# Output gates and compressed scores moved around the last mLSTM head, and a last norm turned by transposes

## The diff under test

In the middle of the program the order of steps changes. The output gates `mo` 0 and 1 no longer stand ahead of the third and fourth mLSTM head; `mB` 2 follows `mB` 1 and `ak` 1 directly. Before `mB` 3 now stand `mo` 0 and the first two compressed scores; the end of head 3 (ScalarE's copies) is a step of its own (`mE`); `mo` 1 stands behind the first selected scores and ahead of `mfac`, and `mo` 2, `mo` 3 and `mg` move one or two places later among the sparse units. At the end of the program, the products with the gains' diagonal become transposes; the gains come from a new input of 128x1024 (`frow`) and are multiplied in by VectorE, which also takes over the evictions that ScalarE did there, while ScalarE does the scaling that VectorE did.

```diff
--- before.py
+++ after.py
@@ -222,14 +222,14 @@
         if i == 11:
             out.append(("cmp2",))
     out += [("mA",)]
-    for h, x in enumerate([("ak", 0), ("ak", 1), ("mo", 0), ("mo", 1)]):
-        out += [("F", *x), ("mB", h), x]
+    out += [("F", "ak", 0), ("mB", 0), ("ak", 0), ("F", "ak", 1), ("mB", 1), ("ak", 1), ("mB", 2)]
 
     seq = [u for i in range(NT) for u in [(i, 0, "c"), (i, 1, "c")] + [(i, f, b) for f in range(2) for b in "sw"]]
     nsa = pipeline("n", seq, [x for x in seq if x[1:] == (1, "w")])
 
-    out += nsa[:2] + [("mfac",)] + nsa[2:7] + [("mo", 2)]
-    between = {0: [("mg", 0)], 1: [("mo", 3)], 2: [("mg", 1)], 3: [("mg", 2)], 4: [("mg", 3)]}
+    out += [("F", "mo", 0)] + [("F", *x) for x in nsa[:2]] + [("mB", 3)] + nsa[:2] + [("mo", 0)] + nsa[3:7]
+    out += [("mE",), nsa[2], ("F", "mo", 1), ("mfac",), ("mo", 1)]
+    between = {0: [("mo", 2)], 1: [("mg", 0)], 2: [("mo", 3), ("mg", 1)], 3: [("mg", 2)], 4: [("mg", 3)]}
     between |= {i: [("wo", 0, m)] for m, i in enumerate((7, 8, 10, 13, 16, 19, 22))}
     out += filled(nsa[7:], "n", seq, between) + [("wo", 0, KD - 1)]
     for m in range(KD):
@@ -662,7 +662,7 @@
         fg = [ar(26 + b, SEQ) for b in range(2)]
         fsl = [ar(24 + b, SEQ) for b in range(2)]
         res = ar(0, KD, SEQ)
-        wdiag = ar(30, KD, P)
+        frow = ar(30, D)
 
         block = ctx.enter_context(nc.Block())
 
@@ -859,11 +859,6 @@
                     act.wait_ge(*at("h", 4, KD - 1))
                     act.dma_start(cmpbf, ins["cmpb"]).then_inc(*done("cmp_in_dma", inc=16))
                     act.dma_start(sel[0:4, :, :], ins["sel"]).then_inc(*done("cmp_in_dma", ("cmpb",), inc=16))
-                if step == ("turn", 0):
-                    for t in range(NT):
-                        act.wait_ge(*at("mm", "fin", t, 0))
-                        nc.scalar.activation(res[:, 2 * t, :], ps(("fin", t, 0))[:, :], ACT.Copy)\
-                            .then_inc(*done("final_act", ("turned", t), ("free", "fin", t, 0)))
                 if step == ("tail", 0):
                     square(7, KD - 2)
                 if k == "tail":
@@ -888,9 +883,9 @@
                             final_root(1)
                         if t % 2 == 0:
                             act.wait_ge(*at("rinv", t // 2))
-                        act.wait_ge(*at("mm", "fin", t, 1))
-                        nc.scalar.activation(res[:, 2 * t + 1, :], ps(("fin", t, 1))[:, :], ACT.Identity, scale=nrm[:, 1, t:t + 1])\
-                            .then_inc(*done("final_act", ("result", 2 * t + 1)))
+                        act.wait_ge(*at("turned", t))
+                        nc.scalar.activation(res[:, 2 * t, :], res[:, 2 * t, :], ACT.Identity, scale=nrm[:, 1, t:t + 1])\
+                            .then_inc(*done("final_act", ("result", 2 * t)))
                 if k == "norm" and a[0] < 7:
 
                     link(nc.scalar.activation(tiny[:, :], eps[:, :], ACT.Sqrt))
@@ -1010,10 +1005,8 @@
                         act.wait_ge(*at("ynf", g, m))
                         nc.scalar.activation(xgh[:, m, :], xs[g % 2][:, m, :], ACT.Copy).then_inc(*done("ynhi", ("ynhi", g, m)))
                 if k == "psp" and a[0] == 2:
-                    for m in range(KD):
-                        last = nc.scalar.activation(wdiag[:, m, :], ident, ACT.Identity,
-                                                    scale=vec[:, V_NORM["final"] + m:V_NORM["final"] + m + 1])
-                    last.then_inc(*done("final_act", ("wdiag",)))
+                    act.wait_ge(*at("mm", "wo", 1, KD - 1))
+                    act.dma_start(frow, ins["frow"]).then_inc(*done("frow_in", ("frow",), inc=16))
                 if k == "pp":
                     i, m = a
                     act.wait_ge(*at("mm", *step))
@@ -1179,8 +1172,10 @@
 
                         act.wait_ge(*at("mm", "KQ", h_, NT - 1))
                         act.dma_start(alibi[:, 0:4, :], ins["alibi"][:, 0:4, :]).then_inc(*done("xin1_alibi", ("alibi", 0), inc=16))
+                if k == "mE" or (k == "mB" and a[0] < M_HEADS - 1):
+                    h_ = M_HEADS - 1 if k == "mE" else a[0]
                     act.wait_ge(*at("numden", h_, NT - 1))
-                    if h_ == M_HEADS - 1:
+                    if k == "mE":
 
                         act.dma_start(alibi[:, 4:8, :], ins["alibi"][:, 4:8, :]).then_inc(*done("alibi_in1", ("alibi", 1), inc=16))
 
@@ -1346,12 +1341,11 @@
                     if m < KD - 1:
                         pe.wait_ge(*at("h", 7, m))
                     for t in tokens:
-                        last = mm(ps(("fin", t, half))[:, tok(m - 4 * half)], h[:, m, tok(t)], wdiag[:, m, :], start=True, stop=True)
+                        last = nc.tensor.transpose(ps(("fin", t, half))[:, tok(m - 4 * half)], h[:, m, tok(t)], ident)
                         if m in (3, KD - 1):
                             last.then_inc(*done("mm", ("mm", "fin", t, half)))
 
                 if k == "turn":
-                    pe.wait_ge(*at("wdiag"))
                     for t in range(NT):
                         open_bank(("fin", t, a[0]))
                     for m in ((0, 1, 2, 3), (4, 5, 6))[a[0]]:
@@ -1835,9 +1829,9 @@
                             dve.wait_ge(*at("rms", 7, t // 2))
                             nc.vector.reciprocal(nrm[:, 1, t:t + 2], nrm[:, 0, t:t + 2]).then_inc(*done("final_dve", ("rinv", t // 2)))
                             dve.wait_ge(*at("rinv", t // 2))
-                        dve.wait_ge(*at("turned", t))
-                        nc.vector.tensor_scalar(res[:, 2 * t, :], res[:, 2 * t, :], nrm[:, 1, t:t + 1], None, ALU.mult)\
-                            .then_inc(*done("final_dve", ("result", 2 * t)))
+                        dve.wait_ge(*at("mm", "fin", t, 1))
+                        nc.vector.scalar_tensor_tensor(res[:, 2 * t + 1, :], ps(("fin", t, 1))[:, :], nrm[:, 1, t:t + 1], frow[:, SEQ:D],
+                                                       ALU.mult, ALU.mult).then_inc(*done("final_dve", ("result", 2 * t + 1)))
                 if k == "he":
                     name, m = a
                     hi, lo = (xgh, xgl) if name in ("kv", "ln1") else (hnh, hnl)
@@ -2033,6 +2027,12 @@
                         dve.wait_ge(*at("hadd", k, a[0] - 1, m))
                     nc.vector.tensor_tensor(h[:, m, :], h[:, m, :], ps(step)[:, :], ALU.add)\
                         .then_inc(*done("h", ("h", ver, m), ("free", *step)))
+                if step == ("turn", 0):
+                    dve.wait_ge(*at("frow"))
+                    for t in range(NT):
+                        dve.wait_ge(*at("mm", "fin", t, 0))
+                        nc.vector.tensor_tensor(res[:, 2 * t, :], ps(("fin", t, 0))[:, :], frow[:, 0:SEQ], ALU.mult)\
+                            .then_inc(*done("final_dve", ("turned", t), ("free", "fin", t, 0)))
                 if k == "tail":
                     m, c = KD - 1, slice(256 * a[0], 256 * a[0] + 256)
                     gb = gsig[m % 2][:, c]
@@ -2553,6 +2553,7 @@
     row = np.concatenate([f["ssm_dt_bias"][0], f["ssm_a_log"][0], qw, qw[half:], qw[:half], kw, kw[half:], kw[:half],
                           f["attn_sinks"][0], inv_freq])
     res["rowb"] = np.broadcast_to(row, (P, NR))
+    res["frow"] = np.broadcast_to(f["final_g_2"], (P, D))
     res["w2c"] = np.stack([f["cmp_k_w2_2"][0], f["cmp_v_w2_2"][0]], 1)
     pe = np.stack([f["cmp_pos_k_2"][0].T, f["cmp_pos_v_2"][0].T], 1)
     res["peT"] = np.concatenate([pe, pe], 0)
```

## The computation

```python
def second_block(...):                                  # cut to what matters
    h = rms_norm_2(x, ln1_g)
    z = h @ w_in                                        # mq, mk, mv, mo (output gates), aq, ak..., ag
    hm = mlstm(mq, mk, mv, mi + b_i, mf + b_f)          # four heads of 128
    hm = rms_norm_2(hm, mlstm_norm_g)
    m_out = hm * sigmoid(mo)
    a_out = nsa(aq, akc, avc, aks, avs, akw, avw, ag, ...)
    x = x + concatenate([m_out, a_out]) @ w_out
    x = x + conv_ffn(rms_norm_2(x, ln2_g), w_up, conv_w, conv_b, w_down)
    x = x + sigmoid(rms_norm_2(x, ple_norm_g) @ w_ple_gate) * (p @ w_ple_proj)
    return rms_norm_2(x, final_g)
```

## The kernel as it stood

| | before |
|---|---|
| median of 3 runs | 1419.25 us |
| profiled execution, its time / its span | 1417.13 / 1415.0 us |
| mean granted TensorE clock | 0.995 |
| TensorE busy (products) | 1376.1 us, 97% of the span |
| VectorE, ScalarE, GpSimd busy | 836.4, 661.4, 527.2 us |
| chain that ended last | TensorE 88%, VectorE 5%, ScalarE 3%, issue 2% |

### Profiler output for the unedited kernel

One profiled execution on the slowest core, in us unless ns is written; L12 is line 12 of the kernel. 1 busy time (PEld: TensorE's weight loads), 2 busy tenths in 40 slices (PEclk: granted clock), 3 DMA queues, 4 the chain that ended last, 5 costly groups with the idle time before them and its releaser, 6 DMA issues.

```text
span 1415.0 us, 18159 instructions
## 1 busy us (share of the span) xinstructions
PE 1376.1 (97%) x6776; PEld 1088.3 (77%) x6776; DVE 836.4 (59%) x1453; ACT 661.4 (47%) x1126; POOL 527.2 (37%) x259
## 2 busy tenths in 40 slices
PE   9999999999999999989999999999999999999998
PEld 6777878777778878856888887775677888888887
DVE  5576464757557764675576514367756654544755
ACT  6654634635455443585555412344555323232553
POOL 2553553635320034455100434124353555555200
PEclk9999999999999999999999999999999999999999
DMA  5322323222123223211334333130012323333331
GB/s 187 90 75 60 90 60 88 77 60 75 62 88 90 91 89 90 75 49 43 89 90 119 90 119 119 31 104 30 16 30 81 99 91 103 91 103 91 118 89 60
DMA packets 33078, 116.82 MB, mean 83 GB/s; under 512 B 3932, under 2 KB 4316, under 8 KB 32736
## 3 DMA queue, kind: packets, MB, share of 16 engines
q1 hardware_dynamic: 31976, 111.85, 26.2%
q10 hardware_dynamic: 1016, 3.81, 0.8%
HBM read 113.55 MB, written 2.10 MB: 82 GB/s over the span
## 4 chain that ended last, share of the span: by engine, by line
PE 88%; DVE 5%; ACT 3%; issue 2%; POOL 1%; DMA 1%; ACTq 0%; DVEq 0%
PE bank L1272 84%; PE bank L1730 1%; PE bank L1573 1%; ACT wsh L846 1%; DMA h<-in_xT 1%; POOL wsl L698 1%; DVE arena L1888 0%; PE bank L1445 0%; POOL arena L756 0%; PE bank L1480 0%; ACT arena L1208 0%; DVE arena L2260 0%; ACT arena L928 0%; DVE arena L1968 0%; POOL arena L779 0%
## 5 line engine op out<-in xcount | busy, mean ns | idle before, releaser
L698 POOL TENSOR_TENSOR wsl<-ring,wsh 128x1024 fp32r<-128x1024 f32 x144 | 349.6, 2429 | 569.0 <-ACT wsh L846 568.9
L846 ACT ACTIVATE wsh<-ring 128x1024 fp32r<-128x1024 f32 x199 | 210.6, 1058 | 493.3 <-PE bank L1272 470.8
L1272 PE MATMUL bank<-parts1h,wsh 128*128 128x512 f32 (+1 forms) x736 | 293.2, 398 | 8.2 <-DVE parts1l L1811 2.1
L1272 PE MATMUL bank<-parts0h,wsh 128*128 128x512 f32 x704 | 282.9, 402 | 3.7 <-issue 1.3
L1272 PE MATMUL bank<-parts1l,wsh 128*128 128x512 f32 (+1 forms) x736 | 286.3, 389 | 0.0
L1272 PE MATMUL bank<-parts1h,wsl 128*128 128x512 f32 (+1 forms) x736 | 286.2, 389 | 0.0
L1272 PE MATMUL bank<-parts0h,wsl 128*128 128x512 f32 x704 | 275.0, 391 | 0.0
L1272 PE MATMUL bank<-parts0l,wsh 128*128 128x512 f32 x704 | 274.7, 390 | 0.0
L1272 PEld LDWEIGHTS bank<-parts1h,wsh 128*128 128x128 f32 x736 | 138.9, 189 | 44.3 <-issue 4.3
L1272 PEld LDWEIGHTS bank<-parts0h,wsh 128*128 128x128 f32 x704 | 132.6, 188 | 38.4 <-issue 6.8
L1272 PEld LDWEIGHTS bank<-parts1h,wsl 128*128 128x128 f32 x736 | 138.9, 189 | 29.0
(11 more groups left out here) (313 smaller groups left out, 1823.1 us busy)
## 6 DMA issues: line engine op xcount, KB each, us to landing
ring<-in_wstream SPq DMA_DIRECT2D x206, 512.0 KB, 3.6
arena<-in_alibi ACTq DMA_DIRECT2D x2, 1024.0 KB, 5.1
outT<-arena SPq DMA_DIRECT2D x8, 256.0 KB, 2.6
h<-in_xT SPq DMA_DIRECT2D x2, 256.0 KB, 5.8
h<-in_xT ACTq DMA_DIRECT2D x2, 256.0 KB, 6.3
h<-in_xT SPq DMA_DIRECT2D x1, 512.0 KB, 8.5
h<-in_xT ACTq DMA_DIRECT2D x1, 512.0 KB, 9.3
arena<-in_cmpb ACTq DMA_DIRECT2D x1, 496.0 KB
```

The source lines that it names most:

```text
L698: return nc.gpsimd.tensor_tensor(dst, src, hi.bitcast(F32), ALU.subtract)
L846: nc.scalar.activation(wsh[n % NSET][:, :], src, ACT.Copy).then_inc(*done("high", ("high", L)))
L1272: return nc.tensor.matmul(*args, **kw)
```

## Expected

The prediction took TensorE as the limit where the change acts: 5.5 us won at the gates less 5.1 given back gains 0.4 us, the end 2.1, so 2.5 us in all: about 1417.0 us, range 1413.5 to 1421.0.

## On the chip

About level: a run takes 0.23% more time than it did.

The changed kernel takes 1423.39 us (median of 20 runs, 1420.19 to 1425.35); the kernel before takes 1419.1 us over as many runs beside it. The ratio is 1.0023, 95% interval 1.0015 to 1.0031: slower by about 3.3 us (2.1 to 4.4). The profiled execution has a span of 1419.3 us at a mean granted clock of 0.991.

The account below looks back on a forecast made before the run.

Parts of the forecast that it names:

- The cost of taking the gate away: Ahead of the third mLSTM head: TensorE waits some 3.3 us, plus 1.8 us at half clock; 5.1 us given back.
- The gain at the third and fourth gate: Output gates three and four: losses of 1.7, 1.9 and 1.9 us were expected to go, 5.5 us in all.
- the hole goes: Between the third and fourth gates: TensorE's idle 1.9 us, waiting for the first head's scaling, was expected to vanish.
- The last norm: End of the program: transposes instead of products with the diagonal save 1.1 and 1.0 us, together 2.1 us.
- sixteen transposes: Last norm: at 0.165 us each instead of 0.23 us for a product, sixteen save 1.1 us.
- the fourteen that hold back the last sums: Last norm: the fourteen turns in 3.37 us, ahead of the last sums, save 1.0 us as transposes.
- strongest way to the other side: Third head wholly at half clock, some 5 us more, about 1422 us; chance of a slower kernel 0.17.

## Afterwards

### Why the prediction was wrong: a price that was right, and a gain that did not come

The forecast was about 1417.0 us, 2.5 us faster; the change makes the kernel 3.3 us slower (ratio 1.0023, 1.0015 to 1.0031; median 1423.39 us, above the range of 1413.5 to 1421.0). The main cause is that the third mLSTM head now stands directly behind the second: TensorE, which sets the end, waits 3.27 us there for VectorE and then runs at half clock, and the head takes 12.18 us; together with the gate of 5.6 us that used to fill the gap, 17.8 us are spent where the kernel before spent 12.8 (905.68 to 918.52 us), 5.0 us more. This move made alone in the kernel before costs 5.7 us (3.5 to 7.8) and shows the same window of 12.18 us; the changed kernel with only one weight split moved from VectorE to GpSimd loses the wait and the half clock, needs 7.18 us for the head, and takes 1416.68 us, by the ratios 5.8 us less than the changed kernel.

**The cost of taking the gate away: right.** For the gate taken from ahead of the third head the prediction counted 3.3 us of waiting and 1.8 us of half clock; they were 3.27 and 1.7. The reading that carries it is the time at which VectorE makes the weighted keys. In the trace before, the first of them were ready at 910.15 us, 2.2 us ahead of TensorE's use (912.39), so nothing showed as a wait; but what made them late did not depend on the gate. VectorE stood in its own list behind a weight split, and that behind ScalarE's copy. "PSUM — Partial Sum Buffer" of the Trainium skill, section "Engine vs sequencer instructions", calls the queues of ScalarE, VectorE and GpSimd strictly first in, first out; the traces agree for VectorE: with the split out of VectorE's list the wait was gone, though ScalarE's copy still took its 1.06 us.

**The gain at the third and fourth gate: the step that failed.** The output gates are four linear layers, `mo` 0 to 3. The prediction counted three losses of the kernel before (a third gate at 7.1 us, a hole of 1.9 us, a fourth gate at 7.3 us, where 5.4 us is full speed: 5.5 us in all) and took all three as gone, because the gates would surround the chain of scaling factors. It looked at TensorE's order alone. After the change the fourth gate is mended (5.58 us), but the third waits 2.45 us and then takes 7.15 us, and the fourth waits 0.83 us for the first head's scaling: 2.45 + 1.75 + 0.83 = 5.0 us are still lost, and 0.5 of 5.5 us gained. The new order put the eviction of the second gate behind the scaling chain in VectorE's list, and the third gate needs that very PSUM bank, since six banks are taken in turn and it stands six places behind. In the kernel before, its bank had last held a compressed score, and the wait was 0.18 us. With the second gate's eviction put ahead of the scaling chain, one swap of steps, the third gate's wait fell to 0.26 us, it took 5.64 us, and the kernel came out level with the kernel before (median 1420.33 us, ratio 1.0001, 0.9990 to 1.0011), 3.1 us less than the changed kernel. No run has this swap and the moved weight split together. So the step "the hole goes" was wrong by one line in VectorE's list. The scaling chain itself did not hold the third gate; the fourth still waited for the first head's scaling, 1.02 us with the swap.

**The last norm: the sum right by luck, both terms off.** Forecast were 1.1 us from sixteen transposes and 1.0 us from the fourteen that hold back the last sums, 2.1 us. The sixteen won 1.8 us (1.91 for 3.73 us): the price of a transpose had been taken from a group of four (0.66 us, 0.165 each), and in a row of sixteen they come every 0.12 us. The fourteen won 1.6 us on TensorE, and the last sums started 1.5 us earlier behind the first of the fourteen (1.69 instead of 3.21 us), but the end came only 0.25 us earlier (10.26 instead of 10.51 us behind that first product). The results leave in eight stores, 2.1 MB in all; the first was issued 3.05 us behind that product instead of 2.82. The first scaling starts 2.30 us behind the product in both traces, since it hangs on the first sums and on ScalarE's table load (1.28 us) and not on the fourteen; but it is now ScalarE's (1.33 us for two) where it was VectorE's (0.88 us for two). From then on the stores fill the transfer queue to the end, where before they broke off once (51 GB/s), until the second half of the results was scaled from 1409.39 us. So the earlier sums closed that break, and the later first store took most of it back. The transfers at the end, in 40 slices each, first before (1400 to 1416 us), then after (1405 to 1420 us):

```profile
GB/s 0 0 0 0 0 0 0 0 0 0 0 0 0 41 0 0 0 0 0 0 215 389 51 282 394 358 384 404 359 394 384 369 384 384 384 108 0 0 0 0
```

```profile
GB/s 0 0 0 0 0 0 0 0 0 0 0 0 0 0 0 0 0 0 0 0 0 306 393 377 377 399 361 393 382 371 388 388 361 404 377 317 0 0 0 0
```

The last norm alone, with the old order, measured 3.5 us faster (1.8 to 5.2), where its trace is 2.0 us shorter between the first turned tile and the end; that lies inside the interval, and the rest is not explained.

**The sum.** From the first product of the second head to the first product of the output projection (898.51 to 971.57 us before, 899.65 to 977.75 after) the changed kernel takes 5.0 us more: 5.0 us lost at the third head, 0.5 us won at the gates, and 0.6 us lost behind a later wait of 1.4 us that both traces have; behind it TensorE ran at a granted clock of 1.00 before (964.19 to 967.42 us) and of 0.55 after (970.12 to 973.93). This 0.6 us need not come from the change: with the new last norm alone, in the old order of steps, the clock at that place was 0.50. With the 2.1 us won at the end that makes about 3 us slower, inside the measured 2.1 to 4.4. The direction hung on the gates: with their 5.5 us the sum would have been nearly as forecast. The prediction also named a strongest way to the other side, a clock at half through the whole third head and 1422 us. That time lies near the measured one by accident: half clock there cost 1.7 us, as counted in the forecast, and what was missing came from the gates.

What the runs leave open is when the clock falls. At the third head and at the third gate the half clock went when the wait went. But it also fell without a wait: at the third gate of the kernel before, where TensorE had waited no more than 0.18 us, and with the third head alone moved, at about 936 us among small products, 24 us behind the last wait. With the split moved, 14.5 us of small products ran at full clock, and behind the wait of 1.4 us the clock fell in one trace and not in another. The same third head with its wait took 12.18 us in two traces and 13.11 us in a third, all by the clock, so a single trace prices such a stretch to about 1 us.

### What to carry to other kernels

Before a filler is taken away from the engine that sets the end, look up when the other engines deliver what comes next, and ask what that time hangs on: if it hangs on their own list and not on the filler, the filler's time comes back as a wait, less the slack that there was (here 3.3 us of a filler of 5.4, with 2.2 us of slack), and here half as much again as half clock. When steps are reordered, walk through the lists of the evicting engines as well as that of the bottleneck: a bank is free only when its eviction's turn comes, and one eviction behind a chain of small operations cost 3.1 us here. Price a small operation from a long row of its kind, and a shorter tail by the transfers that follow it.

### What was not expected of the hardware

A transpose of a 128x128 fp32 tile on TensorE comes every 0.12 us (1.91 us for sixteen), a product of the same shape every 0.23 us (3.73 us for sixteen, each two records): the transpose is one record, the product two. The half clock followed a wait of 1.9 us in the kernel before and of 2.45 and 3.27 us in the changed one: the spacing of the 128x512 products of gate 3 in the changed kernel goes from 0.23 to 0.43 us about 1.3 us after it starts, at a granted clock of 0.50 (943.10 to 946.09 us). "TensorE: Matmul & The Clock Gate" of the Trainium skill, section "What's actually happening", names two levels, 1.2 and 2.4 GHz, and none between; the two spacings agree with that.
